# An encoder layer with 32 experts: gate and up in 4 MB units with rows of 32 KB, and a reordered prologue, first and last expert

## The chip, the cores and the metric

The kernel runs on one core of a Trainium2 chip, in float32. The time is that of the device for one execution, in microseconds; the time of a kernel is the median of its runs. A profile is one further execution, recorded by the hardware, with its own time.

## What is computed

One layer on 256 tokens of width 1024. A first part (RMSNorm, one projection `w_in`, a Fourier mixer on 512 columns and windowed attention on the others, two norms, one projection `w_out`) gives `x`; the second is a mixture of experts in which every token goes to 4 of 32:

```python
logits = h2 @ w_router + b_router
top_vals, top_idx = lax.top_k(logits, 4)
gates = softmax(top_vals)
# for each expert e and the tokens that picked it:
gu  = h2 @ w_gate_up[e] + b_gate_up[e]          # 1024 x 2048
g, up = min(gu[:, ::2], 7), clip(gu[:, 1::2], -7, 7)
act = g * sigmoid(1.702 * g) * (up + 1)
x  += gates[:, e] * (act @ w_down[e] + b_down[e])   # 1024 x 1024
```

Each expert's weights are 8.39 MB for gate and up and 4.19 MB for down, and all 32 experts are loaded: 402.7 of the kernel's 417.8 MB.

## The kernel before, in words

All five engines have a hand-written program, joined by semaphores. **SP** issues nearly all loads on one queue, in its program's order, and waits between them for the buffers to be free. SBUF holds 8 slots of 2 MB for gate and up (`gu`, two experts of 4 units each, 16 KB per partition) and 2 slots of 2 MB for down (`dn`, one expert). A unit of gate and up is 256 rows of the weight; partition p gets rows 2p and 2p+1 of it, one run of 16 KB. The first slots overlie what the prologue uses: `gu` 2 and 3 lie over `toep`, `q_t`, `k_t`, `u_t`, `ch_w`; 4 and 5 over `w_out`; 6 and 7 over `z_sb`, `probs`, `w_in`; `dn` over `w_in`. So SP loads them in the prologue one after the other, each behind the semaphore that says what lies there is used up (L297 to L314).

In the prologue SP loads `x` in two halves of columns and `w_in` in eight chunks of 128 rows with all 1280 columns (5 KB per row). **PE** starts with two matmuls of zeros that nobody reads, transposes `x` chunk by chunk (`x_chunk`), and multiplies each chunk by the q, k, v columns (L927, L928); the Fourier columns of all chunks follow in `fourier_in`. DVE adds the projections' results to `x` in place (`fourier_rows`, `second_rows`), PE transposes the sum for the router (`chunk` gives 128 columns of it with a step of 2), and DVE chooses the experts.

Experts go in pairs (g, p). A *pick* is a matmul that gathers the up to 64 tokens of each of two experts: `hot` (one-hot columns, written by DVE for the first pair and by POOL later) times a chunk of `x`. DVE scales the result into `xe`, and gate and up multiply it by the unit (L1170: 8 matmuls of 512 columns per unit, two side by side on half the columns of PE each; every matmul is two instructions in the trace, so a unit is x16). The result is turned (L1208), DVE and ACT compute the activation, `down` multiplies by `dn` (L1219), ACT copies the result to `y_sb`, and the next expert's `scatter_rows` (L1197) adds it to the four accumulator banks of PSUM. When PE has used a unit it raises `gu_used` or `dn_used`, and SP reloads the slot: gate and up two experts ahead (`next_gu`), down one ahead (`next_dn`). Up to pair 8 (`MIXED`) SP issues an expert's gate and up before its down, behind it down first.

The first expert is special: PE does unit 0 when chunks 0 to 3 have been picked for expert 0 alone, picks chunks 4 to 7 for both experts, unit 1, transposes the biases, unit 2, waits for `trips_ready` (how many pairs there are), picks chunks 0 to 3 for expert 1, unit 3. In the last expert the last unit comes in two halves of columns and the last `w_down` in four loads of 1 MB into free `gu` slots; then two scatters, four copies on ACT and DVE, and four stores of 256 KB.

## Time and profile before

| | us |
|---|---|
| runs: median (lowest to highest of 3) | 1026.76 (1026.66 to 1027.26) |
| profiled execution | 1029.18 |
| its span on the core | 1027.3 |

Its busy times are PE 978.4 us (95% of the span), DVE 207.1 (20%), ACT 124.4 (12%), POOL 100.1 (10%). The profile's page gives the span in 40 slices of 25.7 us. Other views of the same trace are used below: windows (busy time and DMA in chosen stretches), the chain of waits (the work that ended last, followed back step by step), timelines of one engine, and the DMA view (packets and bytes of a stretch). A busy PE is not PE at its peak, and the DMA's share is a mean over 16 engines; packets can overlap a little, so it can pass 1.

### The profile page before, as it was taken

Reading aid. Unit: us, or ns where it says so; the run is one execution under the profiler, and the core shown is the slowest. Engines: PE = TensorE matmul, PEld = TensorE weight load, DVE = VectorE, ACT = ScalarE, POOL = GpSimd, SP = SyncE. Lnnn points to the kernel's source line nnn. Section 1 sums busy time; section 2 is a strip of 40 time slices with the busy share of each in tenths; the row PEclk is TensorE's granted clock in tenths of the full one; section 3 lists DMA queues with packets and bytes.
Section 4 is the critical chain, followed back from the end, with each engine's and each line's share of the span. In section 5 each row is a group of like instructions: output and inputs, shape, how many; then the busy total and the mean of one; then the engine's idle time right before and its main releaser. Section 6 shows DMA issues by size and latency. Waiting matters only on the chain.

```text
span 1027.3 us, 12296 instructions
## 1 busy us (share of the span) xinstructions
PE 978.4 (95%) x4624; PEld 418.4 (41%) x4624; DVE 207.1 (20%) x503; ACT 124.4 (12%) x268; POOL 100.1 (10%) x184
## 2 busy tenths in 40 slices
PE   8999999999989899898989899999999999898997
PEld 4765534343434343343434334343434343332432
DVE  1483312121212111021212101111212121101212
ACT  1052011111110111001101100101111101100111
POOL 0100111010101001010101101010101010010000
PEclk9999999999999999998999999999999999999999
DMA  8994999999999999999999999999999999999996
GB/s 327 281 417 167 340 381 423 429 427 429 429 429 429 429 428 428 429 429 429 428 429 428 427 412 427 420 429 428 427 429 429 428 428 427 429 429 427 427 424 260
DMA packets 34645, 417.83 MB, mean 407 GB/s; under 512 B 4428, under 2 KB 6108, under 8 KB 9924
## 3 DMA queue, kind: packets, MB, share of 16 engines
q1 hardware_dynamic: 34144, 416.99, 97.1%
q10 hardware_dynamic: 484, 0.60, 0.2%
q8 instruction: 12, 0.20, 0.1%
q14 instruction: 5, 0.04, 0.0%
HBM read 416.52 MB, written 1.06 MB: 407 GB/s over the span
## 4 chain that ended last, share of the span: by engine, by line
PE 61%; DMA 35%; SPq 1%; DVE 1%; issue 1%; POOL 0%; ACT 0%; DVEq 0%; ACTq 0%
PE bank L1170 22%; DMA gu<-in_w_gate_up_dram 17%; DMA dn<-in_w_down_dram 17%; PE bank L1219 16%; PE bank L1136 5%; PE bank L1197 4%; PE bank L1007 3%; PE bank L1208 2%; PE bank L927 2%; PE bank L928 1%; PE bank L1230 1%; PE bank L951 1%; DMA w_in_sb<-in_w_in_dram 1%; SPq L246 1%; PE bank L1113 1%
## 5 line engine op out<-in xcount | busy, mean ns | idle before, releaser
L1170 PE MATMUL bank<-gu,xe 128*64 128x512 f32 x2032 | 446.1, 593 | 16.3 <-DMA gu<-in_w_gate_up_dram 16.3
L1170 PEld LDWEIGHTS bank<-gu,xe 128*64 128x64 f32 x2032 | 151.0, 137 | 303.5 <-issue 272.7
L1219 PE MATMUL bank<-dn,ae 128*64 128x512 f32 x992 | 230.4, 616 | 23.2 <-DMA dn<-in_w_down_dram 22.8
L826 DVE TENSOR_TENSOR guf<-bank,b_gu 128x512 f32<-128x512 f32 x64 | 44.0, 687 | 700.4 <-PE bank L1208 700.4
L1219 PEld LDWEIGHTS bank<-dn,ae 128*64 128x64 f32 x992 | 71.6, 141 | 160.4 <-issue 140.0
L437 ACT ACTIVATE gu_sb<-bank 128x512 f32<-128x512 f32 x64 | 38.2, 597 | 421.8 <-PE bank L1170 405.9
L393 POOL COPY pick_now<-picks 128x4 f32 (+2 forms) x47 | 8.8, 187 | 779.8 <-PE bank L1239 760.6
L1197 PE MATMUL bank<-y_sb,scatter 64*128 64x512 f32 x256 | 72.0, 640 | 0.7 <-ACT y_sb L437 0.7
L1136 PEld LDWEIGHTS bank<-hot,x_sb 128*128 128x128 f32 x480 | 57.7, 196 | 11.4 <-issue 11.4
L1136 PE MATMUL bank<-hot,x_sb 128*128 128x128 f32 x480 | 60.5, 285 | 0.0
L1208 PEld LDWEIGHTS bank<-const,gu_sb 128*128 128x128 f32 x256 | 35.7, 209 | 48.2 <-ACT gu_sb L437 24.6
L411 POOL TENSOR_SCALAR hot_gate<-const,pick_now 128x128 f32<-128x128 f32 x64 | 50.6, 798 | 6.7 <-POOL pick_now L393 6.7
L437 ACT ACTIVATE y_sb<-bank 128x512 f32<-128x512 f32 x32 | 19.1, 597 | 238.0 <-PE bank L1219 232.4
L1208 PE MATMUL bank<-const,gu_sb 128*128 128x128 f32 x256 | 47.7, 309 | 0.0
L542 ACT ACTIVATE half_sig<-gate_c 128x256 f32<-128x256 f32 x64 | 26.7, 417 | 94.4 <-DVE gate_c L828 94.4
L403 POOL TENSOR_SCALAR hot<-const,pick_now,small 128x64 f32<-128x64 f32 x60 | 33.6, 578 | 3.1 <-POOL pick_now L393 3.1
L839 DVE SCALAR_TENSOR_TENSOR ae<-half_sig,prod 128x256 f32<-128x256 f32 x64 | 29.2, 457 | 2.5
L1007 PE MATMUL bank<-w_out_sb,mix_t 128*128 128x512 f32 x64 | 28.8, 596 | 0.0
L832 DVE SCALAR_TENSOR_TENSOR prod<-up_c,gate_c 128x256 f32<-128x256 f32 x64 | 27.2, 425 | 2.5
L767 DVE TENSOR_TENSOR xe<-bank,cols 128x512 f32<-128x512 f32 x30 | 20.7, 691 | 25.6 <-PE bank L1136 25.6
L1197 PEld LDWEIGHTS bank<-y_sb,scatter 64*128 64x128 f32 x256 | 19.4, 184 | 10.2 <-ACT y_sb L437 1.6
L927 PE MATMUL bank<-w_in_sb,x_t 128*128 128x512 f32 x32 | 18.4, 659 | 1.6 <-DMA w_in_sb<-in_w_in_dram 1.6
(158 smaller groups left out, 345.8 us busy)
## 6 DMA issues: line engine op xcount, KB each, us to landing
gu<-in_w_gate_up_dram SPq DMA_DIRECT2D x127, 2048.0 KB, 28.0
dn<-in_w_down_dram SPq DMA_DIRECT2D x62, 2048.0 KB, 20.6
w_in_sb<-in_w_in_dram SPq DMA_DIRECT2D x8, 640.0 KB, 9.5
gu<-in_w_down_dram SPq DMA_DIRECT2D x4, 1024.0 KB, 30.7
w_out_sb<-in_w_out_dram SPq DMA_DIRECT2D x1, 2048.0 KB, 18.6
w_out_sb<-in_w_out_dram SPq DMA_DIRECT2D x2, 1024.0 KB, 12.9
gu<-in_w_gate_up_dram SPq DMA_DIRECT2D x2, 1024.0 KB, 36.5
toep<-bias_rows_dram SPq DMA_DIRECT2D x1, 1536.0 KB, 6.8
```

The lines of the kernel that those rows point to most:

```text
L403: last = nc.gpsimd.tensor_scalar(hot[:, t, n * SLOTS:(n + 1) * SLOTS], iota[:, 0:SLOTS], pick_now[:, n, t:t + 1], rstd2[:, t:t + 1], ALU.i ...
L411: last = nc.gpsimd.tensor_scalar(hot_gate[:, t, :], iota, pick_now[:, 2, t:t + 1], pick_now[:, 2, NT + t:NT + t + 1], ALU.is_equal, ALU.mult)
L437: return nc.scalar.activation(dst, src, ACT.Copy, **k)
L826: nc.vector.tensor_tensor(guf[:, :].rearrange("p (j c s) -> p j c s", j=2, c=4), T, bias, ALU.add).then_inc(turned_read, 1)
L839: nc.vector.scalar_tensor_tensor(out=ae[:, a, :, :, :].rearrange("p j h s -> p (j h s)"), in0=half_sig[:, a, :], scalar=1.0, in1=prod[:, a ...
L927: mm(bank[4 + 2 * t][:, :], xt, w_in_sb[:, k, FW:FW + AW], start=first, stop=last)
L1007: ins = mm(bank[4 + 2 * t + h][:, :], mix_t[:, k, t * P:(t + 1) * P], w_out_sb[:, k, h * 512:(h + 1) * 512], start=k == ks[0], stop=k == k ...
L1136: ins = mm(bank[banks[b]][:, k * SLOTS2:(k + 1) * SLOTS2], chunk(t, 4 * b + k), hot[:, t, :], start=t == 0, stop=t == NT - 1)
L1170: ins = mm(bank[n // 2][SLOTS * (n % 2):SLOTS * (n % 2 + 1), :].rearrange("q (m c) -> q m c", c=4), xe[:, 2 * k + r, p, :], by_part[:, r, ...
L1197: ins = mm(acc(t, h)[:, :], scatter[SLOTS * h:SLOTS * (h + 1), t * P:(t + 1) * P], y_sb[SLOTS * h:SLOTS * (h + 1), :], start=False, stop=F ...
L1208: ins = tr(bank[2 - a][:, at:at + P], by_part[:, j, r], ident)
L1219: ins = mm(bank[3][SLOTS * n:SLOTS * (n + 1), :], ae[:, u, r % 2, r // 2, :], dn[u][:, r * D + n * HALF:r * D + (n + 1) * HALF], start=u = ...
```

## The change

- Gate and up are held in 4 slots of 32 KB per partition. A unit of 4 MB is 512 rows of the weight, partition p gets rows 4p to 4p+3, one run of 32 KB. 24 of the 32 experts are loaded in such units (`load_gu_unit`, `next_units`), each when PE has used the two halves of its slot; the others (the first four, the two around pair 8, the last two) in halves of 2 MB with 16 KB of each row (`load_gu`), which PE awaits on semaphores of their own (`gu_first`). PE waits for a 4 MB unit as a whole.
- The sum of `x` and the projections goes to a tensor of its own, `x2`, in the order in which chunks are picked, so that `chunk` is 128 columns in a row; DVE writes it with a step of 128 elements (`x2_rows`). `x_sb` moves to 56 KB, under `gu` 3, `ch_w` and `rows2_sb` under `x2`.
- Prologue: the q, k, v columns of `w_in` are loaded first and the Fourier columns behind `w_f`; PE waits for them ahead of `fourier_in`. An unread matmul of 256 columns stands ahead of the first projection. Unit 2 of expert 0 no longer waits for `pq_ps`, unit 3 is loaded behind `xf_done`.
- First expert: chunks 0 to 3 are picked for both experts ahead of unit 0; units 0 and 1, all other picks with the wait for `trips_ready` between them, unit 2, biases, unit 3. The first `dn` slot is reloaded in two halves, the first when two of its four rows are used.
- Last expert: the first half is turned between the last matmuls; the last load is split in two; down's halves go to two banks and are copied by ACT and DVE; the scatter goes by halves of columns, and three of the four results are copied by ACT.
- PE's program writes out pairs 1 and 9, which wait on `gu_first`, instead of looping over them.

```diff
-    gu = [sb(f"gu{q}", [UNIT], F32, 16 * q) for q in range(GU_RING)]
+    gu_slot = [sb(f"gu_slot{q}", [2 * UNIT], F32, 32 * q) for q in range(GU_SLOTS)]
...
-    x_sb = sb("x_sb", [NT, D], F32, 185.5)
+    x_sb = sb("x_sb", [NT, D], F32, 56)
+    x2 = sb("x2", [NT, D], F32, 185.5)
...
-    w_gu_v = w_gate_up[0].rearrange("e (k p r) n -> e k p (r n)", p=P, r=2)
+    w_gu_v = w_gate_up[0].rearrange("e (u p r) n -> e u p (r n)", p=P, r=4)
...
-    def load_gu(sp, e, k, slot):
-        sp.dma_start(gu[slot][:, :], w_gu_v[bass.ds(e, 1), k].rearrange("a p n -> (a p) n")).then_inc(gu_in[slot], 16)
+    def load_gu(sp, e, k, part):
+        done = gu_in if k % 2 else gu_first
+        rows = w_gu_v[bass.ds(e, 1), k // 2].rearrange("a p n -> (a p) n")
+        sp.dma_start(gu[part][:, :], rows[:, k % 2 * UNIT:(k % 2 + 1) * UNIT]).then_inc(done[part // 2], 16)
+    def load_gu_unit(sp, e, u, slot):
+        sp.dma_start(gu_slot[slot][:, :], w_gu_v[bass.ds(e, 1), u].rearrange("a p n -> (a p) n")).then_inc(gu_in[slot], 16)
...
+    def x2_rows(t, h):
+        return x2[:, t, h * HALF:(h + 1) * HALF].rearrange("n (r p) -> n p r", r=4)
...
         for k in range(KD):
-            sp.dma_start(w_in_sb[:, k, :], w_in_v[:, k, :]).then_inc(win_in[k], 16)
-            if k == 1:
+            sp.dma_start(w_in_sb[:, k, FW:INW], w_in_v[:, k, FW:INW]).then_inc(win_in[k], 16)
+            if k == 2:
                 sp.wait_ge(x_in[0], 16 * NT)
                 load_x(1)
             if k == 3:
...
+        for k in range(KD):
+            sp.dma_start(w_in_sb[:, k, 0:FW], w_in_v[:, k, 0:FW]).then_inc(winf_in, 16)
...
         sp.wait_ge(s["score_sb"], 8)
-        sp.wait_ge(s["pq_ps"], 2)
-        for k in range(2, GU_UNITS):
-            load_gu(sp, 0, k, k)
+        load_gu(sp, 0, 2, 2)
         sp.wait_ge(s["four_ps"], 2)
         sp.dma_start(b_gu_rows[0:2 * E, :], b_gate_up[0].rearrange("e (a n) -> (e a) n", a=2)).then_inc(bgu_in, 16)
         sp.wait_ge(s["projf_ps"], 2 * NT)
         load_gu(sp, 1, 0, GU_UNITS)
+        sp.wait_ge(s["xf_done"], 2 * NT)
+        load_gu(sp, 0, 3, 3)
         sp.wait_ge(s["pv_ps"], 2)
...
+        def next_units(g, p):
+            for u in range(GU_UNITS // 2):
+                sp.wait_ge(gu_used, 2 * GU_UNITS * g + (GU_UNITS * p + 2 * u + 2))
+                load_gu_unit(sp, (2 * g + (p + 2)) % E, u, 2 * p + u)
+        def first_dn():
+            sp.wait_ge(dn_half_used, 1)
+            sp.dma_start(dn[0][:, 0:2 * D], w_dn_v[1, 0][:, 0:2 * D]).then_inc(dn_half_in, 16)
+            sp.wait_ge(dn_used, 1)
+            sp.dma_start(dn[0][:, 2 * D:4 * D], w_dn_v[1, 0][:, 2 * D:4 * D]).then_inc(dn_in[0], 16)
+            sp.wait_ge(dn_used, 2)
+            load_dn(sp, 1, 1)
         sp.wait_ge(s["trips_ready"], 1)
-        last_pair = load_count(sp, 0)
-        with sp.Fori(0, MIXED) as g:
+        next_gu(0, 0)
+        first_dn()
+        next_gu(0, 1)
+        next_dn(0, 1)
+        with sp.Fori(1, MIXED) as g:
             for p in range(2):
-                next_gu(g, p)
+                next_units(g, p)
                 next_dn(g, p)
         sp.wait_ge(s["bgu_ps"], 1)
         sp.dma_start(b_down_sb[0:E, :], b_down[0]).then_inc(bdown_in, 16)
...
         with sp.Fori(MIXED + 1, last_but_one) as g:
             for p in range(2):
                 next_dn(g, p)
-                next_gu(g, p)
+                next_units(g, p)
         next_dn(last_but_one, 0)
         next_gu(last_but_one, 0)
         next_dn(last_but_one, 1)
         next_gu(last_but_one, 1, range(GU_UNITS - 1))
...
-            sp.dma_start(gu[q][:, 0:2 * D], w_dn_v[E - 1, q // 2][:, q % 2 * 2 * D:(q % 2 + 1) * 2 * D]).then_inc(gu_in[q], 16)
+            if q < LAST_DN - 1:
+                sp.dma_start(gu[q][:, 0:2 * D], w_dn_v[E - 1, q // 2][:, q % 2 * 2 * D:(q % 2 + 1) * 2 * D]).then_inc(last_dn_in[q], 16)
+                continue
+            sp.dma_start(gu[q][:, 0:D], w_dn_v[E - 1, 1][:, 2 * D:3 * D]).then_inc(last_dn_in[q], 16)
+            sp.dma_start(gu[q][:, D:2 * D], w_dn_v[E - 1, 1][:, 3 * D:4 * D]).then_inc(last_half_in, 16)
...
-            a.dma_start(out[0, t * P:(t + 1) * P, HALF:D], out_sb[:, t, HALF:D]).then_inc(y_out[1], 16)
+            a.wait_ge(last_scat[0], t + 1)
+            copy(out_sb[:, t, 0:HALF], acc(t, 0)[:, :]).then_inc(final_sb[0], 1)
+        a.wait_ge(last_scat[1], NT)
+        copy(out_sb[:, NT - 1, HALF:D], acc(NT - 1, 1)[:, :]).then_inc(final_sb[0], 1)
+        a.wait_ge(final_sb[0], NT + 1)
+        a.dma_start(out[0, P:SEQ, HALF:D], out_sb[:, 1, HALF:D]).then_inc(y_out[1], 16)
     @block.vector
...
             for h in range(2):
                 v.wait_ge(s["projf_ps"], 2 * t + h + 1)
-                xs = x_sb[:, t, h * HALF:(h + 1) * HALF]
-                nc.vector.scalar_tensor_tensor(out=xs, in0=bank[4 + 2 * t + h][:, :], scalar=rstdf[:, t:t + 1], in1=xs,
+                nc.vector.scalar_tensor_tensor(out=x2_rows(t, h), in0=bank[4 + 2 * t + h][:, :].rearrange("n (p r) -> n p r", r=4), scalar=rstdf[:, t:t + 1],
+                                               in1=x_sb[:, t, h * HALF:(h + 1) * HALF].rearrange("n (p r) -> n p r", r=4),
...
         pe.wait_ge(s["consts_made"], 1)
+        def unread(n):
+            mm(bank[7][:, 0:n], picks[:, 0:P // 4, :].rearrange("p a n -> p (a n)"), picks[:, 0:n // 4, :].rearrange("p a n -> p (a n)"), start=True, stop=True)
         for n in range(2):
-            mm(bank[7][:, :], picks[:, 0:P // 4, :].rearrange("p a n -> p (a n)"), picks[:, 0:P, :].rearrange("p a n -> p (a n)"), start=True, stop=True)
...
                 x_chunk(k + 1)
+            if k == 0:
+                unread(2 * P)
...
                              start=k == 0, stop=k == KD - 1)
...
         def chunk(t, k):
-            return x_sb[:, t, :].rearrange("n (q p r) -> n q r p", p=P, r=2)[:, k // 2, k % 2]
+            return x2[:, t, k * P:(k + 1) * P]
...
-        def first_pick(to, experts, at, n, tiles=range(NT)):
-            lo, hi = experts[0] * SLOTS, (experts[-1] + 1) * SLOTS
+        def first_pick(to, at, tiles=range(NT)):
             for t in tiles:
-                pe.wait_ge(s["first_hot"], 2 * t + experts[-1] + 1)
-                for k in range(n):
-                    ins = mm(to[:, k * (hi - lo):(k + 1) * (hi - lo)], chunk(t, at + k), hot[:, t, lo:hi],
+                pe.wait_ge(s["first_hot"], 2 * t + 2)
+                for k in range(2):
+                    ins = mm(to[:, k * SLOTS2:(k + 1) * SLOTS2], chunk(t, at + k), hot[:, t, :],
                              start=t == 0 and k == 0, stop=t == NT - 1, skip_group_check=True)
             return ins
...
-                pe.wait_ge(gu_in[slot], 16 * g + 16)
-                by_part = gu[slot][:, :].rearrange("q (r a m h c) -> q r a h m c", r=2, a=2, h=2, c=4)
+                    pe.wait_ge(rows_copied, k - 1)
+                slot = 2 * p + k // 2
+                if k % 2 == 0 and parts:
+                    pe.wait_ge(gu_first[slot], 16 * parts)
+                else:
+                    pe.wait_ge(gu_in[slot], 16 * g + 16)
...
                 for r in range(2):
                     for n in range(2):
                         ins = mm(bank[a][SLOTS * n:SLOTS * (n + 1), :].rearrange("q (m c) -> q m c", c=4), xe[:, 2 * GU_UNITS - 2 + r, p, :],
                                  by_part[:, r, a, n], start=False, stop=r == 1)
+                    if a == 1 and r == 0:
+                        turn(2 * g + p, 0)
                 ins.then_inc(gu_half if a == 0 else gu_used, 1)
...
-        def down(g, p):
+        def down(g, p, first=False, second=False):
...
+                if u == 0 and second:
+                    pe.wait_ge(dn_half_in, 16)
...
+                    if u == 0 and r == 1 and first:
+                        ins.then_inc(dn_half_used, 1)
                 ins.then_inc(dn_used, 1)
...
+        def last_scatter(i):
+            for h in range(2):
+                pe.wait_ge(last_y_sb[h], 1)
+                pe.wait_ge(scat_sb, i + 1)
+                for t in range(NT):
+                    mm(acc(t, h)[:, :], scatter[SLOTS * h:SLOTS * (h + 1), t * P:(t + 1) * P], y_sb[SLOTS * h:SLOTS * (h + 1), :],
+                       start=False, stop=False, skip_group_check=True).then_inc(last_scat[h], 1)
...
             elif first:
-                gate_up(g, p, first, range(1))
+                gate_up(g, p, first, parts, range(2))
                 pe.wait_ge(s["first_sb"], 2)
-                first_pick(bank[3], (0, 1), 4, 4).then_inc(rows_ps, 1)
-                gate_up(g, p, first, range(1, 2))
+                first_pick(bank[3], 4).then_inc(rows_ps, 1)
+                pe.wait_ge(s["trips_ready"], 1)
+                first_pick(bank[2], 6).then_inc(rows_ps, 1)
+                gate_up(g, p, first, parts, range(2, 3))
                 bias_columns()
-                gate_up(g, p, first, range(2, 3))
-                pe.wait_ge(s["trips_ready"], 1)
-                first_pick(bank[2], (1,), 0, 4).then_inc(rows_ps, 1)
-                gate_up(g, p, first, range(3, GU_UNITS))
+                gate_up(g, p, first, parts, range(3, GU_UNITS))
                 gates_columns()
-                pe.wait_ge(rows_copied, 2)
             else:
...
             if last:
                 scatter_rows(i - 1, range(1, 2)).then_inc(scattered, 1)
+                turn(i, 1)
...
-        iteration(0, 0, first=True)
+        iteration(0, 0, 1, first=True)
         last_pair = load_count(pe, 0)
-        iteration(0, 1)
-        with pe.Fori(1, MIXED + 2) as g:
+        iteration(0, 1, 1)
+        for p in range(2):
+            iteration(1, p, 2)
+        with pe.Fori(2, MIXED + 1) as g:
             for p in range(2):
                 iteration(g, p)
+        for p in range(2):
+            iteration(MIXED + 1, p, 3)
         add_biases()
         with pe.Fori(MIXED + 2, last_pair) as g:
             for p in range(2):
                 iteration(g, p)
...
```

## Rows read from the trace of the kernel before

**Rows 1.** The page, part 2: DMA busy and GB/s in 40 slices, and the bytes.

```profile
DMA  8994999999999999999999999999999999999996
GB/s 327 281 417 167 340 381 423 429 427 429 429 429 429 429 428 428 429 429 429 428 429 428 427 412 427 420 429 428 427 429 429 428 428 427 429 429 427 427 424 260
DMA packets 34645, 417.83 MB, mean 407 GB/s; under 512 B 4428, under 2 KB 6108, under 8 KB 9924
```

**Rows 2.** The chain of waits, 70 to 184 us: start us, us, what.

```profile
70.66 0.87 PE bank L980 x8
...
109.78 1.44 PE bank L1113 x12
111.22 3.58 PE bank L1170 x16
114.81 2.08 PE bank L1113 x16
...
134.41 7.09 PE bank L1219 x32
...
158.71 3.97 PE bank L1136 x32
...
169.91 13.73 PE bank L1170 x64
```

**Rows 3.** Windows of 3 us; last two columns: DMA share, GB/s.

```profile
114.00:117.00 3.00, 3.00 (x22) 2.14 (x20) 0.57 (x6) 0.00 (x0) 1.76 (x3) 1.00 0.61 158
...
138.00:141.00 3.00, 3.00 (x18) 1.00 (x16) 0.00 (x0) 0.00 (x0) 0.00 (x0) 1.00 0.81 259
...
144.00:147.00 3.00, 3.00 (x18) 1.00 (x16) 0.00 (x0) 0.00 (x0) 0.00 (x0) 1.00 1.02 421
```

**Rows 4.** The timeline of SP's DMA issues: start us, us of issuing, what, count.

```profile
138.26 3.74 SPq L249 DMA_DIRECT2D dn<-in_w_down_dram  x2
...
166.65 3.77 SPq L249 DMA_DIRECT2D dn<-in_w_down_dram  x2
173.56 0.34 SPq L246 DMA_DIRECT2D gu<-in_w_gate_up_dram  x1
```

**Rows 5.** The timeline of DVE, 92 to 106 us: start us, us, operation.

```profile
94.73 1.06 DVE L677 TENSOR_REDUCE sum_a<-sqa 128x128 f32<-128x512 f32 x1 [1.58 <-ACT sqa L483]
...
103.08 0.75 DVE L718 SCALAR_TENSOR_TENSOR x_sb<-bank,small,x_sb 128x512 f32<-128x512 f32 x1 [2.05 <-PE bank L1007]
...
103.97 0.54 DVE L744 TENSOR_SCALAR hot<-iota,route,small 128x64 f32<-128x64 f32 x2
```

**Rows 6.** The timeline of PE, first 9 us; in brackets idle before, releaser.

```profile
1.36 3.78 PE L875 MATMUL bank<-picks 128*128 128x512 f32 x4 [1.36 <-POOL picks L375]
...
8.02 1.22 PE L927 MATMUL bank<-w_in_sb,x_t 128*128 128x512 f32 x1 [1.63 <-DMA w_in_sb<-in_w_in_dram]
```

**Rows 7.** The chain of waits in the first projection, 10 to 17 us.

```profile
10.94 1.71 PE bank L927 x2
...
15.28 0.86 PE bank L927 x2
```

**Rows 8.** The DMA view of 300 to 580 us, then of 18 to 22 us.

```profile
DMA packets 8237, 119.98 MB, mean 429 GB/s; under 512 B 914, under 2 KB 914, under 8 KB 914
...
q1 hardware_dynamic: 8237, 119.98, 100.7%
...
DMA packets 387, 1.70 MB, mean 425 GB/s; under 512 B 43, under 2 KB 56, under 8 KB 387
...
q1 hardware_dynamic: 387, 1.70, 102.5%
```

**Rows 9.** The chain of waits, 784 us to the end.

```profile
784.00 7.04 PE bank L1219 x32
...
793.55 37.84 DMA gu<-in_w_gate_up_dram
...
1013.04 7.11 PE bank L1230 x32
```

More of the change, by code:

```diff
@@ L57 @@
 LAST_DN = 4
+GU_SLOTS = GU_RING // 2
 MIXED = E // 4
@@ L361, in _ @@
             sp.dma_start(out[0, t * P:(t + 1) * P, 0:HALF], out_sb[:, t, 0:HALF]).then_inc(y_out[0], 16)
-        for h in range(2):
-            sp.wait_ge(y_out[h], 16 * NT)
+        sp.wait_ge(final_sb[1], 1)
+        sp.dma_start(out[0, 0:P, HALF:D], out_sb[:, 0, HALF:D]).then_inc(y_out[0], 16)
+        sp.wait_ge(y_out[0], 16 * (NT + 1))
+        sp.wait_ge(y_out[1], 16)
     @block.gpsimd
@@ L502, in second_norm @@
             lo, hi = halves[0] * HALF, (halves[-1] + 1) * HALF
-            nc.scalar.activation(junk2[:, lo:hi], x_sb[:, t, lo:hi], ACT.Square, accum_out=dst).then_inc(s["sq_done"], 1)
+            nc.scalar.activation(junk2[:, lo:hi], x2[:, t, lo:hi], ACT.Square, accum_out=dst).then_inc(s["sq_done"], 1)
         def transposed(t, b):
@@ L527, in _, with iteration @@
                  bank[3][:, 2 * P * j:2 * P * (j + 1)].rearrange("p (m c) -> p m c", m=4)).then_inc(s["bgu_sb"], 1)
-        def iteration(g, p, units=DN_UNITS):
+        def iteration(g, p, last=False):
             i = 2 * g + p
@@ L546, in iteration @@
             copy(scatter[:, :], bank[2][:, 0:SEQ]).then_inc(scat_sb, 1)
-            a.wait_ge(dn_used, 2 * DN_UNITS * g + (DN_UNITS * p + units))
+            if last:
+                a.wait_ge(last_y[0], 1)
+                copy(y_sb[0:SLOTS, :], bank[3][0:SLOTS, :]).then_inc(last_y_sb[0], 1)
+                return
+            a.wait_ge(dn_used, 2 * DN_UNITS * g + DN_UNITS * (p + 1))
             copy(y_sb[:, :], bank[3][:, :]).then_inc(y_copied, 1)
@@ L862, in _ @@
         iteration(last_pair, 1, more=False)
[L864 to L866 removed]
+        v.wait_ge(last_y[1], 1)
+        nc.vector.tensor_copy(y_sb[SLOTS:SLOTS2, :], bank[0][SLOTS:SLOTS2, :]).then_inc(last_y_sb[1], 1)
+        v.wait_ge(last_scat[1], 1)
+        nc.vector.tensor_copy(out_sb[:, 0, HALF:D], acc(0, 1)[:, :]).then_inc(final_sb[1], 1)
     @block.tensor
@@ L1084, in begin_sums @@
             pe.wait_ge(s["x2_done"], 2 * t + h + 1)
-            mm(acc(t, h)[:, :], ident, x_sb[:, t, h * HALF:(h + 1) * HALF], start=True, stop=False, skip_group_check=True)
+            mm(acc(t, h)[:, :].rearrange("n (p r) -> n p r", r=4), ident, x2_rows(t, h), start=True, stop=False, skip_group_check=True)
         def add_biases():
@@ L1125, in _ @@
         rank(1)
-        first_pick(bank[0], (0,), 0, 2, range(1))
+        first_pick(bank[0], 0, range(1))
         for t in range(NT):
@@ L1146, in gates_columns, with gate_up @@
             ins.then_inc(s["gt_ps"], 1)
-        first_pick(bank[0], (0,), 0, 2, range(1, 2)).then_inc(s["first_ps"], 1)
-        first_pick(bank[3], (0,), 2, 2).then_inc(s["first_ps"], 1)
-        def gate_up(g, p, first, units=range(GU_UNITS)):
+        first_pick(bank[0], 0, range(1, 2)).then_inc(s["first_ps"], 1)
+        first_pick(bank[3], 2).then_inc(s["first_ps"], 1)
+        def gate_up(g, p, first, parts, units=range(GU_UNITS)):
             i = 2 * g + p
@@ L1240, in gates_by_slot, with iteration @@
             ins.then_inc(scat_ps, 1)
-        def iteration(g, p, first=False, more=True):
+        def iteration(g, p, parts=0, first=False, more=True):
             i = 2 * g + p
@@ L1296, in _ @@
                 iteration(g, p)
-        iteration(last_pair, 0)
-        iteration(last_pair, 1, more=False)
-        for t in range(NT):
-            scatter_rows(2 * last_pair + 1, range(t, t + 1)).then_inc(last_rows, 1)
+        iteration(last_pair, 0, 4)
+        iteration(last_pair, 1, 4, more=False)
+        last_scatter(2 * last_pair + 1)
     block.__exit__(None, None, None)
```

100 lines of the change are left out of this document (54 added, 46 removed).

## The prediction

> **What bounds the kernel now.** I read the page first: its DMA line stands at 9 from the eighth slice on and GB/s at about 428, while 417.83 MB have to come in [rows 1]. At 428 GB/s those bytes take 976 us of a span of 1027.3, so 51 us are time in which the DMA engines moved less than they can. PE is busy 95% of the span, yet it isn't the bound: from the start of one gate and up (141.50, the end of the down at 134.41) to the next (169.91) it takes 28.4 us, 4.0 of them picks that every second expert has [rows 2], so 26.4 per expert in the mean, against 12.58 MB, which is 29.4 us of loading. So from here on three things are worth money: the rate of the full stream, the idle time of the DMA ahead of it, and the tail behind the last load. Second, the windows of 3 us show where the idle lies: the nine from 114 to 141 us moved 9.0 MB where 428 GB/s gives 11.6, and from 144 on the stream is full [rows 3]. Before 114 all that fits into SBUF has been loaded anyway; the stream then waits for the first expert to give back its slots. Third, the chain of waits gives PE's own order there [rows 2], and SP's issues when each slot was loaded again [rows 4].
>
> **The change: first expert and its reloads.** One 2 MB load takes 4.9 us at 428 GB/s. I count from the end of expert 0's first unit, 111.22 + 3.58 = 114.80 us, when the first reload can be issued [rows 2]. Before, the fifth reload (the first of `dn`) was issued at 138.26, 23.5 us later [rows 4], and the four ahead of it fill 19.6: 3.9 us of idle DMA.
> In the changed order PE does units 0 and 1, then all picks, then units 2 and 3. The picks of chunks 4 to 7 for both experts and of chunks 0 to 3 for the second took 2.08 + 2.03 us in two groups of x16 (the first of them stands) [rows 2]. Now chunks 0 to 3 are picked for both experts at once ahead of unit 0. A group of 12 with 64 columns took 1.44 us, 120 ns each, one of 16 with 128 columns 130 ns each [rows 2], so the wider ones ahead of unit 0 cost about 0.1 us more and the 16 left behind it take 1.9: PE gets 2.2 us back, and units 0 to 3 end at 0, 3.6, 9.1 and 13.7 us instead of 15.9. The wait for the counts (`trips_ready`) moves up to behind unit 1; DVE writes them long before (its work on them follows the first rows at once), so I put it at nothing; if that cover were gone it would be paid out of these 2.2 us. DVE's rows for units 2 and 3 are two halves of 128 x 256 instead of 512 and 256 and lie beside the second pick.
> Down then starts at 17.4 instead of 19.6 and its `dn` slot is reloaded in two halves of 1 MB, the first after half of the unit's 3.5 us [rows 2]: issued at about 19.5, when the four gate and up loads have just run out (19.6). The second half (21.3, needed at 22.0) is in time and the second unit (24.9, needed at 24.5) 0.4 late. So 3.9 us of idle become 0.4.
> Is this given back later? The next release that was tight is `dn` for expert 2: issued 28.4 us after the one before [rows 4] while six loads take 29.4. PE is 2.2 earlier, and up to 0.5 more by the pick at 158.71: its 32 instructions took 124 ns each with weights read at every second element, transposes with contiguous weights 109 [rows 2], and the new `x2` makes the weights contiguous. It stays just in time. The next are the 4 MB units: expert 4's first can be issued only when two units of expert 2 are used, 3.4 us after 173.56 [rows 2, 4], that is at 59.5 in the new count, and the stream wants it at 59.2: 0.3 us lost. After that PE gains 2.9 us per expert on the stream. So of 3.9 us 3.2 are won. Pairs 1 and 9 of PE are written out, which is more code to bring in; from expert 4 on PE's slack covers a stall in it, in pair 1 it would be paid.
> Against it: unit 0 itself starts later, since the first pick now waits for both experts' rows of `hot` (one more of two operations that take 0.54 together, [rows 5]) and is wider: 0.35 us. `x2` is written with a step of 512 B. No row shows such a write; contiguous, the sum took 0.75 for 512 columns, and a reduction that reads with such a step took 1.06 for 512 [rows 5], so each lies between 0 and 0.35 us more, and one or two of the eight stand on the path: I take 0.15. The rest hide behind PE's projections. **First expert: 2.7 us won**, ends 1.2 and 3.4.
>
> **Prologue.** The first projection starts at 8.02, when `w_in`'s first 640 KB are in [rows 6]. Now its q, k, v columns come first, 384 KB: 0.26 MB less at 428 GB/s is 0.6 us. Its first matmuls ran at 1.2 GHz (a pair of 512 columns took 1.71 us at 10.94, 0.86 at 15.28, [rows 7]); the level rose at about 13.5, after 5.4 us of work without a break. PE had worked from 1.36 to 6.39 before that, at the low level, and then stood still for 1.6 us waiting for `w_in` [rows 6]. The low level cost half of those 5.4 us, 2.7. The filler matmul of 256 columns (0.85 us at the low level, from 3.78 for x4 with 512 columns, [rows 6]) covers the break until 7.25, and the projection starts at 7.4. Two ends: the level rises as late as before, and 0.3 us are won; or it is high when the projection starts, 3.3. I take 2.7, nearer the upper end, since the break is what the two stretches differ in. All behind it is PE's chain, then DVE, ACT and POOL in turn, so the whole shifts. What hides the moved loads: the Fourier columns come after q, k, v as eight loads more on SP's queue; they end about 7.5 MB into the stream, near 23 us at the 327 GB/s of the first slice [rows 1], and are wanted when the projection is through: two tiles of eight chunks at 0.86 us for 512 columns and half of it for 256 [rows 7] from 7.4 on, 28 us. Without that cover `fourier_in` waits, and with it all behind. Unit 3 of expert 0 is loaded after `xf_done`, because `x_sb` lies there now: it falls into the slice from 77 to 103 us, where the DMA moved only 167 GB/s [rows 1], 30 us ahead of use. **2.7 us won.**
>
> **Rate of the stream.** In a full window 8237 packets took 100.7% of 16 engines' 280 us, 914 of them tiny: 616 ns for each row of 16 KB. In another 387, 56 of them small, took 102.5% of 4 us: 198 ns for rows of 5 KB [rows 8]. A line through both is 38.0 ns per KB and 8 ns per packet. With rows of 32 KB 24 of the 32 experts have 256 packets for gate and up instead of 512; 6144 packets fewer over 16 engines, 8 ns each, are 3.1 us, and half of those loads' closing packets go too. **3.2 us won**; ends: 0 (a 32 KB row may travel as two packets) and 4.
> The Trainium skill speaks of this in "DMA: Bandwidth & Descriptors", Why small descriptors are slow: some 3 cycles of overhead per packet, at the 850 MHz it names for the fabric 3.5 ns. By that, as an estimate, this term would be 1.4 us; the rows say twice that, and I go by them.
>
> **Tail.** The turn of the first half moves between the last matmuls: DVE's work for it starts 1 us sooner, PE's last matmuls end 0.7 later. Down (from 1013.04 on, [rows 9]) starts about 0.35 us sooner. Scattering by halves lets the copies start in step, but its last matmul ends about 1 us later, as the two halves overlap less. Sum 0, ends -0.8 and +0.8 us. The loads of the last two experts stay in 2 MB units.
>
> **Sum.** 2.7 + 2.7 + 3.2 = 8.6 us. The profiled execution took 1029.18 us (span 1027.3), so 1020.6 for it; it lies 2.4 above the median of 1026.76, and from that I predict 1018.2.
>
> **Rivals.** *Rows of 32 KB bring nothing*, as the fixed 8 ns belong to each 16 KB: 1021.4. For it: no row shows a packet of more than 16 KB. *The level of the clock rises no earlier*: 2.4 us less, 1020.6; both together 1023.8. *The DMA runs dry (slower)*: with 4 MB units PE starts a pair of units only when 4 MB are in, and the slots come free in pairs. From expert 17 on `dn` and gate and up are issued only behind down. At 784.00 a down starts that frees its first slot 3.5 us later, at 787.5, and the load issued last there, at 793.55, lands 37.84 us on [rows 9]. Its batch of six takes 29.4 us, so it began near 800.4, with 1.6 for landing: 11 us of cover. 3.5 us of it go to the pair's later start and up to 4 to a lag of PE behind picks. It decides from the point where that cover is used up; each further us is lost once per expert, and 1 us over some 20 experts with 4 MB units would give 1038. Against it: the cover left, some 3.5 us. *Longer rows slow the HBM side*: a load of rows further apart falls below 428 GB/s. The 201 MB in such units take 470 us, each per cent 4.7 us, so slower than before from 1.2% on, and at 3% 1035.5. Against it: 5 and 16 KB rows lie on one line. The Trainium skill (the same page, Latency and other measured facts) tells of such a loss at row pitches of 512 KiB and above; no run here shows one.
>
> **How the numbers follow.** Forecast 0.52, rows without gain 0.16, clock no earlier 0.16, both 0.06, dry DMA 0.04, slower HBM 0.03, and 0.03 for releases that come out so that the first expert's gain is gone (1021). The range 1014.8 to 1024.2 takes in the ends of the terms. About 0.2% is what a measurement here can tell from no change. Faster 0.88, same 0.06, slower 0.06.
>
> **What would show it.** Right: GB/s of the middle slices at about 430 and about 6000 packets fewer; first matmuls of the projection at 0.86 us a pair; reloads from about 112 us on without a gap. Wrong: packets as before; DMA tenths below 9 in the middle; PE waiting for `trips_ready` or for the Fourier columns.

## Result: 0.39% faster, less than half of what was forecast, and the profile after

| | us |
|---|---|
| kernel before, median of 20 runs | 1027.76 (1025.64 to 1031.44) |
| changed kernel, median of 20 runs | 1024.17 (1022.51 to 1025.93) |
| ratio | 0.9961, 95% interval 0.9954 to 0.9969 |
| profiled execution of the changed kernel | 1023.2, its span 1021.2 |

The time fell by 3.6 us, where 8.6 were forecast. The two profiled executions stand further apart (1029.18 and 1023.2 us) than the medians, since the one of before lies above its median and the one of after below. So the traces serve to find places, and sizes come from the medians and ratios.

The page of the changed kernel, part 2, answers to [rows 1]:

```profile
DMA  8987899999999999999999999999999999999996
GB/s 313 277 361 273 363 381 428 420 431 431 434 431 431 430 429 425 431 433 435 429 431 431 415 419 429 424 431 429 429 431 433 430 431 431 431 428 427 431 421 248
DMA packets 28917, 417.90 MB, mean 409 GB/s; under 512 B 3306, under 2 KB 5238, under 8 KB 10336
```

Most slices of the full stream now stand at 429 to 435 GB/s instead of 427 to 429, and there are 5728 packets fewer. The DMA view of the same 280 us as in [rows 8]:

```profile
DMA packets 5486, 120.47 MB, mean 430 GB/s; under 512 B 608, under 2 KB 608, under 8 KB 608
...
q1 hardware_dynamic: 5486, 120.47, 100.3%
```

In the same time 120.47 MB came in instead of 119.98, which is 0.41% more.

PE's first microseconds, in its timeline (start us, us, operation, in brackets idle before), and then the chain of waits; they answer to [rows 6] and [rows 7]:

```profile
5.91 0.60 PE L928 MATMUL bank<-picks 128*128 128x256 f32 x2
6.76 1.12 PE L985 MATMUL bank<-w_in_sb,x_t 128*128 128x512 f32 x2 [0.25 <-DMA w_in_sb<-in_w_in_dram]
```

```profile
8.31 0.86 PE bank L985 x2
...
99.07 1.11 DVE x L771
...
102.74 3.55 PE bank L1144 x4
107.55 1.57 PE bank L1171 x12
109.12 7.02 PE bank L1231 x32
116.14 1.98 PE bank L1171 x16
118.12 3.58 PE bank L1231 x16
...
127.76 3.49 PE bank L1144 x4
131.47 7.02 PE bank L1284 x32
...
155.70 3.77 PE bank L1194 x32
```

The start is as hoped or better: the projection runs at 0.86 us a pair from its second pair on, and the last sum of `x` is written at 99.07 instead of 103.08 ([rows 5]). But of these 4.0 us only 2.1 are left at the first gate and up (109.12, before 111.22) and 2.9 at the first down (131.47, before 134.41), although the regrouped picks should have added 2.2 by the first down. Between them stand two rows `L1144`, 3.55 and 3.49 us. This is `begin_sums`, which starts the accumulators with a product of `x2` and the identity; the change rewrote that line, which the excerpt of the diff leaves out. In the chain of the kernel before, the first of the two is a row that no group of rows showed; the second stands only in PE's timeline (start us, us, operation, in brackets idle before), where PE did it while DVE computed the activation, and still waited for DVE afterwards:

```profile
106.50 1.80 PE bank L1085 x4
```

```profile
131.98 1.88 PE L1085 MATMUL bank<-x_sb,const 128*128 128x512 f32 x4
...
134.41 5.80 PE L1219 MATMUL bank<-dn,ae 128*64 128x512 f32 x26 [0.33 <-DVE ae L839]
```

The same instructions (two matmuls of 128x512, four rows of the trace) took 1.80 us there. The change gave `x2` the order of the picks, so PE now reads its moving operand (the one that is not loaded as weights) with a step of 512 B, at half the pace, both times ahead of what the stream waits for. The first product costs 1.75 us more. The second no longer fits under DVE's work: down starts 131.47 - 112.63 = 18.84 us after the end of unit 0, where 17.4 were forecast.

What that did to the stream stands in SP's timeline and the windows of 3 us of the changed kernel ([rows 4] and [rows 3]; last two columns of a window: DMA share, GB/s):

```profile
133.38 0.33 SPq L359 DMA_DIRECT2D dn<-in_w_down_dram  x1
135.09 0.33 SPq L361 DMA_DIRECT2D dn<-in_w_down_dram  x1
138.53 0.33 SPq L265 DMA_DIRECT2D dn<-in_w_down_dram  x1
```

```profile
129.00:132.00 3.00, 3.00 (x9) 0.84 (x9) 2.64 (x7) 0.96 (x3) 0.19 (x1) 1.00 1.01 431
132.00:135.00 3.00, 3.00 (x18) 1.00 (x16) 0.18 (x1) 0.00 (x0) 1.57 (x2) 1.00 0.91 317
135.00:138.00 3.00, 3.00 (x18) 1.00 (x16) 0.00 (x0) 0.00 (x0) 0.00 (x0) 1.00 1.02 336
138.00:141.00 3.00, 3.00 (x18) 1.00 (x16) 0.00 (x0) 0.60 (x1) 0.00 (x0) 1.00 0.92 341
141.00:144.00 3.00, 3.00 (x18) 1.00 (x16) 0.00 (x0) 0.00 (x0) 0.00 (x0) 1.00 0.98 325
144.00:147.00 3.00, 3.00 (x18) 1.00 (x16) 0.00 (x0) 0.00 (x0) 0.00 (x0) 1.00 1.01 431
```

Unit 0 ended at 109.12 + 3.51 = 112.63 us, and the first reload of `dn` was issued 20.75 us later, where 19.5 were forecast. The four loads ahead of it last 19.6, so the queue ran empty, and what was then issued came in at 317 to 341 GB/s until 144 us. The DMA's share stays at 0.91 to 1.02 in these windows, so the packets that were under way took longer; why, no run tells.

The end, in the chain, answers to [rows 9]:

```profile
789.47 35.43 DMA gu_slot<-in_w_gate_up_dram
...
824.95 7.09 PE bank L1231 x32
...
965.35 31.12 DMA gu_slot<-in_w_gate_up_dram
...
1006.39 7.02 PE bank L1300 x31
```

PE waits for 4 MB units with the stream full. From the landing at 996.47 to the end of the span it is 24.7 us. In the kernel before the load with the same place in the chain landed at 1002.75, 24.5 us ahead of its end, so the tail is worth nothing, as forecast.

### The profile page after: what moved, and what is told of

The parts are those of the page before. It is cut to its first block, busy times and chain, and to the rows that moved or that the text cites. A ratio compares the mean times of both kernels' runs of the same rounds, so it can differ in the third digit from the quotient of the medians.

```text
span 1021.2 us, 12028 instructions
## 1 busy us (share of the span) xinstructions
PE 968.2 (95%) x4612; PEld 414.5 (41%) x4612; DVE 209.9 (21%) x503; ACT 125.0 (12%) x269; POOL 100.1 (10%) x184
## 4 chain that ended last, share of the span: by engine, by line
PE 58%; DMA 39%; SPq 1%; DVE 1%; issue 0%; POOL 0%; ACT 0%; DVEq 0%
DMA dn<-in_w_down_dram 22%; PE bank L1231 21%; DMA gu_slot<-in_w_gate_up_dram 17%; PE bank L1284 15%; PE bank L1194 4%; PE bank L1260 3%; PE bank L1066 3%; PE bank L1271 2%; PE bank L985 1%; PE bank L1144 1%; PE bank L1300 1%; PE bank L986 1%; PE bank L1009 1%; DMA w_in_sb<-in_w_in_dram 0%; PE bank L1318 0%
## 5 line engine op out<-in xcount | busy, mean ns | idle before, releaser
L1231 PE MATMUL bank<-gu_slot,xe 128*64 128x512 f32 x2032 | 444.4, 593 | 18.3 <-DMA gu_slot<-in_w_gate_up_dram 18.3
L1231 PEld LDWEIGHTS bank<-gu_slot,xe 128*64 128x64 f32 x2032 | 154.4, 137 | 301.1 <-issue 280.1
L1284 PE MATMUL bank<-dn,ae 128*64 128x512 f32 x992 | 226.8, 607 | 25.7 <-DMA dn<-in_w_down_dram 25.7
L1194 PEld LDWEIGHTS bank<-hot,x 128*128 128x128 f32 x480 | 54.7, 192 | 11.4 <-issue 11.4
L1194 PE MATMUL bank<-hot,x 128*128 128x128 f32 x480 | 57.6, 278 | 0.0
L484 ACT ACTIVATE y_sb<-bank 128x512 f32<-128x512 f32 (+1 forms) x32 | 19.1, 597 | 238.2 <-PE bank L1284 232.9
L880 DVE TENSOR_SCALAR gate_c<-guf 128x256 f32<-128x256 f32 x64 | 18.8, 294 | 2.2
```

The lines of the kernel that those rows point to most:

```text
L484: return nc.scalar.activation(dst, src, ACT.Copy, **k)
L1194: ins = mm(bank[banks[b]][:, k * SLOTS2:(k + 1) * SLOTS2], chunk(t, 4 * b + k), hot[:, t, :], start=t == 0, stop=t == NT - 1)
L1231: ins = mm(bank[n // 2][SLOTS * (n % 2):SLOTS * (n % 2 + 1), :].rearrange("q (m c) -> q m c", c=4), xe[:, 2 * k + r, p, :], by_part[:, r, ...
L1284: ins = mm(bank[3][SLOTS * n:SLOTS * (n + 1), :], ae[:, u, r % 2, r // 2, :], dn[u][:, r * D + n * HALF:r * D + (n + 1) * HALF], start=u = ...
```

## The experiments

The theory after reading both traces: PE's reading of `x2` with a step costs what is missing. The rivals are that one of the two large terms, the start or the longer rows, did not come. The runs came in three sets, each beside its own runs of the kernel before. The changed kernel was timed again in the first and in the third; the second and the third ran on the same chip.

**The changed kernel again**, no edit (first and third set).

> The changed kernel itself, beside which the other three of this call are read. Ratio to the kernel before 0.996, as measured: some 4 us less, where 8.6 were forecast.

> The changed kernel as it is, beside the others of this call. Both theories: a ratio of 0.996 to the kernel before.

Measured: 1023.98 us, ratio 0.9959 (0.9945 to 0.9973), and 1023.62 us, 0.9965 (0.9953 to 0.9977). The runs of the first set stand against the one, those of the second and third against the other.

**`begin_sums` reads `x2` in a row** (first set); the number and sizes of the matmuls are the same, and the result lies in a row in PSUM both times. This kernel leaves out putting the columns of `x2` back into their place, so its output is another one; which expert a token goes to does not hang on it.

```diff
-            mm(acc(t, h)[:, :].rearrange("n (p r) -> n p r", r=4), ident, x2_rows(t, h), ...)
+            mm(acc(t, h)[:, :], ident, x2[:, t, h * HALF:(h + 1) * HALF], ...)
```

> The changed kernel, but PE reads x2 contiguously when it begins the sums (the residual's columns then stand in the order of the picks, so this output is another). Theory: reading with a step of 512 B as the moving operand takes 3.55 us where the kernel before took 1.80, twice, both on the way to the first reloads; then the four matmuls fall back to about 1.8 us, unit 0 ends 1.7 us and the first down starts 3.2 us earlier, and the time falls by 2.5 to 3.2 us against the changed kernel. Rival, the missing gain is lost in the full stream or in the clock: the matmuls get shorter but the time stays within 0.7 us.

Measured: 1020.63 us, ratio 0.9932 (0.9918 to 0.9947), 3.35 us below the changed kernel. Its chain, and then two of its windows:

```profile
102.34 1.80 PE bank L1144 x4
...
107.17 7.02 PE bank L1231 x32
...
128.06 7.09 PE bank L1284 x32
```

```profile
132.00:135.00 3.00, 3.00 (x18) 1.00 (x16) 0.00 (x0) 0.00 (x0) 0.00 (x0) 1.00 1.01 412
...
138.00:141.00 3.00, 3.00 (x18) 1.00 (x16) 0.00 (x0) 0.00 (x0) 0.00 (x0) 1.00 1.03 429
```

The product is back at 1.80 us, and the stream moves 412 and 429 GB/s where it had 317 and 341. The theory stands: the highest of its six times, 1021.99 us, lies below the lowest of the changed kernel in that set, 1022.97. Of the missing 5.0 us the step costs 3.35 by the medians, 2.8 by the ratios. In its trace down starts 17.4 us after the end of unit 0, as forecast: 128.06 - (107.17 + 3.51).

**Rows of 16 KB, each half issued and awaited alone** (first set).

```diff
-                sp.wait_ge(gu_used, ... + 2 * u + 2)
-                load_gu_unit(sp, (2 * g + (p + 2)) % E, u, 2 * p + u)
+                for k in (2 * u, 2 * u + 1):
+                    sp.wait_ge(gu_used, ... + k + 1)
+                    load_gu(sp, (2 * g + (p + 2)) % E, k, GU_UNITS * p + k)
...
```

> The changed kernel with all gate and up in 2 MB halves with 16 KB of each row, issued and awaited one by one, so without rows of 32 KB anywhere. Theory, a row costs a fixed 8 to 10 ns whatever its length: packets of 16 KB at 613 ns again, 3 to 4 us more than the changed kernel. Rival, the 32 KB rows win nothing in the time, or the coarser units give it back: within 0.7 us of the changed kernel or below it.

Measured: 1026.23 us, ratio 0.9983 (0.9975 to 0.9992), 2.25 us above the changed kernel, less than the 3 to 4 us that were expected.

**Rows of 16 KB, but issued and awaited in pairs** (second set; the two halves behind one wait), which tells the length of the rows from the steps of 4 MB.

> The changed kernel, but each 4 MB unit of gate and up is issued as two transfers of 2 MB, one right behind the other when both parts are free, so that rows in flight are 16 KB and the slots come free in the same 4 MB steps. Theory (what the 2 MB halves lost, 2.25 us, is the cost of a packet: 16 KB rows pay it twice as often): slower than the changed kernel by about 2.2 us, a ratio near 0.998. Rival (the loss is in the steps by which slots come free or in the number of transfers waited for, not in the rows): within 0.5 us of the changed kernel, near 0.996.

Measured: 1026.57 us, ratio 0.9996 (0.9986 to 1.0005), 3.0 us above the changed kernel on this chip (3.2 by the ratios). Its DMA view of 300 to 580 us:

```profile
DMA packets 8242, 119.98 MB, mean 429 GB/s; under 512 B 919, under 2 KB 919, under 8 KB 919
```

Packets and bytes are again those of the kernel before, so the gain belongs to the rows, not to the steps in which slots come free. Of the forecast 3.2 us the two runs give 2.3 and 3.0 by the medians.

**The start as before** (second set): `w_in` in whole chunks, the second half of `x` after the second, no filler.

```diff
-            sp.dma_start(w_in_sb[:, k, FW:INW], w_in_v[:, k, FW:INW]).then_inc(win_in[k], 16)
-            if k == 2:
+            sp.dma_start(w_in_sb[:, k, :], w_in_v[:, k, :]).then_inc(win_in[k], 16)
+            if k == 1:
...
-        for k in range(KD):
-            sp.dma_start(w_in_sb[:, k, 0:FW], w_in_v[:, k, 0:FW]).then_inc(winf_in, 16)
...
-            if k == 0:
-                unread(2 * P)
...
-        pe.wait_ge(winf_in, 16 * KD)
```

> The changed kernel with the start of the kernel before: the chunks of w_in whole, with their Fourier columns, the second half of x after the second chunk, no filler on TensorE. Theory (the earlier start of the first projection, 6.76 against 8.02 us, at 0.86 us a pair from its second pair on, is what brings x2 4.0 us earlier, and it reaches the end of the run): slower than the changed kernel by 2.7 to 4 us, a ratio of 0.9985 to 0.9998. Rival (the transfers of the first experts set when the stream is full, and the start is hidden by them): slower by 0 to 1 us.

Measured: 1026.49 us, ratio 0.9990 (0.9980 to 1.0000), 2.9 us above the changed kernel on this chip, 2.6 by the ratios. PE's timeline:

```profile
8.09 1.25 PE L981 MATMUL bank<-w_in_sb,x_t 128*128 128x512 f32 x2 [1.77 <-DMA w_in_sb<-in_w_in_dram]
9.13 1.06 PE L982 MATMUL bank<-w_in_sb,x_t 128*128 128x256 f32 x2
9.98 1.92 PE L981 MATMUL bank<-w_in_sb,x_t 128*128 128x512 f32 x2
...
12.68 1.02 PE L981 MATMUL bank<-w_in_sb,x_t 128*128 128x512 f32 x2
```

The break of 1.77 us is back and with it matmuls at the 1.2 GHz level (1.92 us for a pair that takes 1.02 at the higher one). The last sum of `x` was written at 102.58, 3.5 us later than in the changed kernel's trace, and 2.6 to 2.9 us of it reach the end: that is what the start is worth.

**No filler ahead of the first projection** (first set).

```diff
-            if k == 0:
-                unread(2 * P)
```

> The changed kernel without the unread matmul of 256 columns. Theory, the filler brings the clock up early and what it wins carries through to the end: the first projection's matmuls take 0.86 us instead of 0.43 up to 12 or 13 us, the first gate and up starts 2.5 to 3 us later, and the time grows by 2 to 3 us. Rival, a gain of the prologue is swallowed by a stream that is full anyway: the time stays within 0.7 us. Second rival, the earlier landing of the q, k, v columns is enough for the clock: no matmul changes.

Measured: 1024.44 us, ratio 0.9971 (0.9958 to 0.9984), 0.5 us above by the medians, 1.2 by the ratios, with overlapping intervals: not to be told from nothing. PE's timeline shows why:

```profile
6.71 1.10 PE L983 MATMUL bank<-w_in_sb,x_t 128*128 128x512 f32 x2 [0.53 <-DVE x_t L641]
7.64 0.59 PE L984 MATMUL bank<-w_in_sb,x_t 128*128 128x256 f32 x2
8.07 1.02 PE L983 MATMUL bank<-w_in_sb,x_t 128*128 128x512 f32 x2
```

Without the filler PE stands still for 0.53 us, and the second pair runs at 2.4 GHz all the same. This is the second rival: the earlier landing of the q, k, v columns is enough for the clock. The filler, on which the prediction put the rise of the clock, isn't what raised it.

**The first slot of down loaded again whole** (second set).

```diff
-            sp.wait_ge(dn_half_used, 1)
-            sp.dma_start(dn[0][:, 0:2 * D], ...).then_inc(dn_half_in, 16)
             sp.wait_ge(dn_used, 1)
-            sp.dma_start(dn[0][:, 2 * D:4 * D], ...).then_inc(dn_in[0], 16)
+            load_dn(sp, 1, 0)
...
```

> The changed kernel, but the first slot of down is loaded again whole after its second half was read, as in the kernel before, instead of in two halves. Theory (the stream is dry when the first slots of the first down come free, so 1.7 us between the two issues, 133.4 and 135.1 us in the trace, are time in which 1 MB could already run): slower by 0.5 to 1.7 us than the changed kernel, a ratio of about 0.9965 to 0.9975 to the kernel before. Rival (the halves' 8 KB packets are themselves slow, 345 ns a packet on the mean, and the halves buy nothing): within 0.4 us of the changed kernel.

Measured: 1023.99 us, ratio 0.9965 (0.9953 to 0.9977), the same as the changed kernel on this chip. Two of its windows:

```profile
135.00:138.00 3.00, 3.00 (x16) 1.01 (x14) 0.00 (x0) 0.00 (x0) 0.00 (x0) 1.00 0.73 180
138.00:141.00 3.00, 3.00 (x16) 1.00 (x14) 0.00 (x0) 0.60 (x1) 0.00 (x0) 1.00 0.98 421
```

The first is lower than with the halves (180 against 336 GB/s), the next is higher (421 against 341). Over the five windows from 132 to 147 us it is 5.15 MB here and 5.25 with the halves. Issued into an empty queue the halves bring nothing that reaches the end. The rival's reason, that packets of 8 KB are slow in themselves, is not borne out: with `x2` read in a row the same halves came in while the stream moved 412 GB/s from 132 to 135 us.

**The sums begun by ScalarE** (second set), so that PE neither reads `x2` with a step nor does the product at all.

```diff
-            pe.wait_ge(s["x2_done"], 2 * t + h + 1)
-            mm(acc(t, h)[:, :].rearrange("n (p r) -> n p r", r=4), ident, x2_rows(t, h), ...)
+            pe.wait_ge(sums_begun, 2 * t + h + 1)
...
+        def begin_sums(t):                                   # on ScalarE
+            a.wait_ge(s["x2_done"], 2 * t + 2)
+            for h in range(2):
+                copy(acc(t, h)[:, :].rearrange("n (p r) -> n p r", r=4), x2_rows(t, h)).then_inc(sums_begun, 1)
```

> The changed kernel, but the output sums are begun by copies of x2 into the PSUM banks on ScalarE, which reads x2 in the order of the picks and writes columns in place, instead of by TensorE's products with the identity. Theory (TensorE's reading of x2 with a step costs 3.55 us instead of 1.80, twice, and it stands ahead of the first gate and up and of the first down): the products leave TensorE, so first gate and up comes at least 1.75 us and first down at least 3.3 us earlier than in the changed kernel, and the time falls by 3.3 to 5 us against it, to a ratio of about 0.992 to 0.991 to the kernel before. Rival (ScalarE's copies with a step are slow too, and stand in the chain of the second norm and of the logits): the copies of 128x512 take 1 to 2 us each, four of them, and what TensorE wins is lost there: within 1 us of the changed kernel (0.995 to 0.997).

Measured: 1022.46 us, ratio 0.9953 (0.9938 to 0.9968), 1.2 us below the changed kernel, with overlapping intervals: in the rival's range, but its reason does not show. In the trace ScalarE's copies delayed nobody in the chain; PE lost time itself, as its timeline and a window show (the third number from the end is the granted clock as a share of full speed):

```profile
104.61 0.64 PE L1148 MATMUL bank<-route,const 128*128 128x32 f32 x2 [1.74 <-DVE route L796]
...
106.76 2.91 PE L1179 MATMUL bank<-hot,x 128*128 128x128 f32 x12
...
130.87 8.69 PE L1292 MATMUL bank<-dn,ae 128*64 128x512 f32 x32 [1.09 <-DVE ae L900]
```

```profile
105.00:110.00 5.00, 5.00 (x24) 4.67 (x25) 1.44 (x5) 1.83 (x2) 0.00 (x0) 0.50 1.03 439
```

The product had filled PE's waits for DVE's choice of experts and for the first activation. With it gone PE stood still for 1.74 and 1.09 us, the clock fell to 0.50, the twelve picks took 2.91 us and down 8.69 (1.60 and 7.09 in the rows of the next run). In this execution what the products had cost came back as waiting and as a lower clock. That the missing cover lowered the clock is not shown: the traced execution took 1025.55 us, 3.1 above the median of its six runs, and the same window shows a granted clock of 0.83 in one of three traces of the changed kernel, and 0.68 to 0.79 in those of the runs with 16 KB rows, the old start and no filler, all of which keep the product on PE.

**ScalarE copies `x2` back into columns in place, PE reads the copies in a row** (third set).

```diff
+        def in_place(t):                                     # on ScalarE
+            a.wait_ge(s["x2_done"], 2 * t + 2)
+            for h in range(2):
+                copy(x2_c[t][h][:, :].rearrange("n (p r) -> n p r", r=4), x2_rows(t, h)).then_inc(x2_c_done, 1)
...
-            mm(acc(t, h)[:, :].rearrange("n (p r) -> n p r", r=4), ident, x2_rows(t, h), ...)
+            mm(acc(t, h)[:, :], ident, x2_c[t][h][:, :], ...).then_inc(x2_c_read, 1)
```

> The changed kernel, but ScalarE copies x2 out of the order of the picks into columns in place (four copies of 128x512, as it did into PSUM in the run before, 2.0 us a pair), and TensorE begins the sums from these copies, read in a row. Theory (all that the step in x2 costs is TensorE's reading of it, 1.75 us twice; ScalarE is idle where it copies, and TensorE keeps its cover and its clock, other than where the products had left it): as the run with the output's columns out of place, a ratio of 0.993, some 3 us below the changed kernel. Rival (ScalarE's copies delay the second norm or the logits, or the load that waits until the copy's place is read costs what is won): within 1 us of the changed kernel, 0.995 to 0.997.

Measured: 1021.43 us, ratio 0.9943 (0.9931 to 0.9956), 2.2 us below the changed kernel; the interval reaches from the theory's 0.993 to the rival's 0.995. PE's timeline shows the product at its old price (1.96 us in this view of the kernel before, too), and down at full speed:

```profile
103.10 1.96 PE L1157 MATMUL bank<-x_c,const 128*128 128x512 f32 x4
...
106.49 1.60 PE L1184 MATMUL bank<-hot,x 128*128 128x128 f32 x12
...
128.98 7.09 PE L1297 MATMUL bank<-dn,ae 128*64 128x512 f32 x32 [0.31 <-DVE ae L904]
```

**The same with four small loads moved** behind the q, k and v chunks (third set).

```diff
-            if k == 3:
+            if k == KD - 1:
                 sp.dma_start(const[:, P:NCONST], consts[:, P:NCONST]).then_inc(const_in, 16)
```

> As the copies by ScalarE, and the four small loads (constants, relative bias, sinks, router's bias) are issued behind the eight q, k and v chunks of w_in instead of behind the fourth. Theory (the queue moves only 173 GB/s from 12 to 15 us since these loads stand ahead of the fifth chunk, and in some runs the first projection waits 0.2 to 0.5 us for that chunk): x2 comes up to 0.5 us earlier, faster by 0 to 0.5 us than the copies alone. Rival (the projection waits later for the constants instead): within 0.3 us, or slower.

Measured: 1020.07 us, ratio 0.9930 (0.9917 to 0.9942), 3.55 us below the changed kernel and 7.5 below the one before: the version to take over. Against the copies alone it is 1.4 us, with overlapping intervals, and its trace doesn't show the gain: the last sum of `x` was written at 100.41 there and at 99.59 with the copies alone (in three traces of the changed kernel it was written at 98.72, 99.07 and 99.98). Whether the move of the small loads helps stays open.

## Why the prediction was wrong in size and right in sign

**The step that failed** is the first expert's term, "2.7 us won". The prediction priced the step in `x2` only where DVE writes it: "I take 0.15" for writes of 512 columns. It read the order of `x2` as a gain for the picks and looked for a price at the writer, and never asked who else reads `x2`. `begin_sums` does, twice, on PE, ahead of the first gate and up and in the gap ahead of the first down. It takes 3.55 and 3.49 us instead of 1.80 and 1.88, and the second was hidden before; reading in a row gave 2.8 to 3.35 us of device time back. This reading was not bounded at all, though the row of 1.80 us stood in the chain between the rows that the prediction used. So the term came out below its lower end of 1.2, as a loss, and of the prediction's own signs of being right the third, reloads without a gap, failed. The Trainium skill bears on it too: "SBUF — State Buffer", Door 1: The DMA port swizzle, says that SBUF has lines of 16 bytes, that each access that crosses to a new line pays for it, and that in float32 a step is free up to 4 elements. The trace agrees, with a step of 128 elements and 3.55 us instead of 1.80.

- **The rest of that term was right.** With `x2` read in a row, unit 0 ended at 107.17 + 3.51 = 110.68, down started 17.4 us later, as forecast, and the first reload of `dn` was issued at 130.04, 19.4 us later (forecast 19.5). The forecast release times hold once the product has its old length. The write with a step is at the upper end of its bound, 1.10 us instead of 0.75 (the timeline of DVE after, below), which is 0.2 more than the value taken.

```profile
99.07 1.10 DVE L771 SCALAR_TENSOR_TENSOR x<-bank,small,x 128x512 f32<-128x512 f32 x1 [1.70 <-PE bank L1066]
```

- **Picks.** The contiguous weights were a gain, 3.77 us for 32 instead of 3.97, less than the 0.5 allowed for.
- **Prologue, 2.7 forecast:** 2.6 to 2.9 measured by the run with the old start. The size held, its reason only in part: the clock was high from the first pairs on, as the smaller first chunk shortened the break by itself; the filler's part could not be told from nothing. (Its price of 0.85 us is 0.95 by the row that it names, 3.78 for x4; nothing hangs on it.) `x2` came 3.5 to 4.0 us earlier in the traces, more than 2.7, and not all of it reached the end: that the two nearly cancel is luck.
- **Rate, 3.2 forecast:** 2.3 and 3.0 in the two runs with 16 KB rows. Rows and forecast agree within the runs' uncertainty. Some 0.6 us of it may be the clock and not the rows: in the traces of both runs it took 7.0 and 7.1 us from the first product to the first gate and up, in that of the changed kernel 6.5. The estimate of 1.4 us, worked out from the Trainium skill's "DMA: Bandwidth & Descriptors", Why small descriptors are slow, lies below both runs.
- **Tail, 0 forecast:** 24.7 against 24.5 us, nothing.
- **The rivals.** Rows without gain and the clock no earlier are out by the runs that undo them. Dry DMA: PE's waits in the middle end with a load landing while DMA stands at 9 and near 430 GB/s, so neither that nor a slower HBM came. The time is near the 1023.8 that the prediction gave for the first two rivals together, by chance, as both of these gains came. The rival with the first expert's gain gone (1021, chance 0.03) named the right place, but late releases as the reason and a smaller loss.
- **The sum.** By the medians start 2.9, rows 2.3 to 3.0, tail 0 make 5.2 to 5.9 us; the kernel won 3.6, so the first expert lost 1.6 to 2.3 where it was to win 2.7. This takes the terms as independent. Of these 4.3 to 5.0 us the product's reading is 2.8 to 3.35 and the write 0.2. The 0.8 to 2.0 left are about as wide as one ratio's interval reaches to either side (1.0 to 1.5 us), and no run tells what they are. One candidate is the clock, which fell ahead of the first gate and up in some traces (a window at 0.83 in one of three of the changed kernel) and not in others.

## What to carry to other kernels

When a change gives a tensor another order, list every instruction that reads or writes it, engine by engine, and put a price on each, above all on those that the change was not made for. Before taking work off an engine, see what it covers: PE's waits for DVE stayed when the products were gone. A load that was split so that it could start sooner was worth nothing here, where it was issued into an empty queue; what it is worth with a full one no run shows.

## What the runs showed that was not expected

- PE's pace depends on the layout of the moving operand: two matmuls of 128x512 in float32 (x4 in the trace) took 3.55 us with columns 512 B apart and 1.80 in a row, with the same weights, sizes and output in a row in PSUM.
- ScalarE's copy with the same step took 1.0 us for 128x512 (2.06 for the pair) against 0.60 for a copy of the same size out of PSUM. The two differ in where they read, too, so how much of it is the step is not shown:

```profile
95.15 2.06 ACT L487 ACTIVATE x_c<-x 128x512 f32<-128x512 f32 x2
...
100.13 0.60 ACT L487 ACTIVATE x_t<-bank 128x512 f32<-128x512 f32 x1 [1.48 <-PE bank L1126]
```

- A break of PE of 0.53 us ahead of the first projection left its first pairs at the level of 2.4 GHz, one of 1.77 us did not; one of 1.74 us ahead of the first picks (with the sums begun by ScalarE) was followed by 0.50 in the window from 105 to 110 us. Whether the product was worth its time as cover is not shown: the run that leaves it on PE and feeds it in a row was 1.0 us below the one without it by the medians, with overlapping intervals.
